# A transformer-like layer on eight cores: how the adaLN shift and scale sums reach the feature partitions

### What is the reference?

```python
def ada_params(cond, w_ada, b_ada):
    mod = jax.nn.silu(cond) @ w_ada + b_ada
    shift, scale, gate = jnp.split(mod, 3, axis=-1)
    ...
# one layer
shift, scale, gate = ada_params(c, w_ada, b_ada)          # latent tokens
cshift, cscale, cgate = ada_params(c_ctx, w_ada, b_ada)   # context tokens
h  = rms_norm(x, norm_g) * (1.0 + scale) + shift
hc = rms_norm(ctx, norm_g) * (1.0 + cscale) + cshift
z  = h @ w_in                                             # 1024 features in, 3584 out
...                                                       # gMLP unit, neighbourhood attention
new_x = x + gate * (concat(out_a, out_b) @ w_out)
```

### What does the change do?

`pick`, a 128 x 2 matrix with 0.5 on the partitions of the two conditions in every strip, goes, with the two VectorE instructions that built it. `turn_mods` no longer multiplies a 128 x 128 block of the copied sums with `pick` (which selects, adds the four strips and halves in one step); it transposes the whole block into bank 4. VectorE then adds the four strips of each column (`tensor_reduce`, 128 x 4 results from 16 columns of the bank, for one j), and `make_cols` reads those sums from SBUF. The halving moves into ScalarE's copy.

```diff
@@ mod_places
-        at = 4 * GROUPED[group_of(j)].index(j)
-        return banks[:, B_MOD, at:at + 2], banks[:, B_MOD, at + 2:at + 4]
+        places = sorted(other % 3 for other in GROUPED[group_of(j)])
+        at = 2 * places.index(j % 3) * P
+        return banks[:, B_MOD, at:at + 2 * P].rearrange("p (s q c) -> p s c q", s=2, q=QUADS)[:, :, 0:2, :]
@@ turn_mods (TensorE)
-                if i == 0:
-                    pe.wait_ge(pick_made, 1)
                 pe.wait_ge(mods_taken, i + 1)
                 ...
                         at = (2 * places.index(j % 3) + s) * P
-                        last = nc.tensor.matmul(mod_places(j)[s], mod_part[i % 2][:, at:at + P], pick[:],
-                                                start=True, stop=True)
+                        last = nc.tensor.transpose(banks[:, B_MOD, at:at + P], mod_part[i % 2][:, at:at + P], ident[:])
                 last.then_inc(mods_turned, 1)
@@ take_mods (ScalarE)
-                nc.scalar.activation(mod_part[j % 2][:, part], banks[:, B_MOD, part], ACT.Copy).then_inc(mods_taken, 1)
+                nc.scalar.activation(mod_part[j % 2][:, part], banks[:, B_MOD, part], ACT.Copy, scale=0.5
+                                     ).then_inc(mods_taken, 1)
@@ make_cols (VectorE)
                 dve.wait_ge(mods_turned, group_of(j) + 1)
-                shift, scale = mod_places(j)
+                nc.vector.tensor_reduce(mod_sum[:, j % 2], mod_places(j), AX.X, ALU.add).then_inc(mods_folded, 1)
+                dve.wait_ge(mods_folded, j + 1)
+                shift, scale = (mod_sum[:, j % 2, s] for s in range(2))
                 nc.vector.tensor_scalar(b_col[:, :, j], shift, ...)
                 nc.vector.tensor_scalar(a_col[:, :, j], scale, ...).then_inc(cols_made, 1)
@@ VectorE, before its loop over j
-            dve.wait_ge(ident_ready, 1)
-            nc.vector.tensor_reduce(pick[:], ident[:].rearrange("p (q c) -> p c q", q=QUADS)[:, 0:2, :], AX.X, ALU.add
-                                    ).then_inc(picked, 1)
-            dve.wait_ge(picked, 1)
-            nc.vector.tensor_scalar(pick[:], pick[:], 0.5, None, ALU.mult).then_inc(pick_made, 1)
```

More of the change, by code:

```diff
@@ L151, in build_program @@
     scale1 = sb("scale1", [P, KT])
-    cond_tanh, pick = sb("cond_tanh", [P, 2 * KT]), sb("pick", [P, 2])
+    cond_tanh, mod_sum = sb("cond_tanh", [P, 2 * KT]), sb("mod_sum", [P, 2, 2, 2])
     gq = sb("gq_scaled", [P, 1])
@@ L224, in build_program @@
     ident_cleared, ident_ready, half_ready = sem("ident_cleared"), sem("ident_ready"), sem("half_ready")
-    consts_ready, cond_tanhed, cond_cleared, cond_made, picked, pick_made = (
-        sem(n) for n in ("consts_ready", "cond_tanhed", "cond_cleared", "cond_made", "picked", "pick_made"))
+    consts_ready, cond_tanhed, cond_cleared, cond_made, mods_folded = (
+        sem(n) for n in ("consts_ready", "cond_tanhed", "cond_cleared", "cond_made", "mods_folded"))
     mods_summed, mods_taken, mods_turned, cols_made = (
```

### Where does the old version spend its time?

The page is one execution under the profiler, slowest core; times in us unless marked ns, Lnnn a source line. Parts: engine busy times, 40 slices in busy tenths (PEclk is TensorE's granted clock), DMA queues, the critical chain, the costliest instruction groups (busy, mean ns, idle before and its releaser), DMA issues.

```text
span 384.9 us, 6072 instructions; the slowest of 8 cores (380.3 to 384.9 us)
## 1 busy us (share of the span) xinstructions
PE 372.6 (97%) x2242; PEld 305.6 (79%) x2242; DVE 201.6 (52%) x454; ACT 171.4 (45%) x357; POOL 98.9 (26%) x93
## 2 busy tenths in 40 slices
PE   8699999999999999999999999999999899999996
PEld 8486677888888888888888888878787788788885
DVE  1355566685666604679314784543566566313322
ACT  3234236662545413625434912454697677602200
POOL 2100000432222001052550530007369856100000
PEclk9769999999999999999999999999999999999999
DMA  7998764349777443873729337314466673603022
GB/s 196 308 320 262 242 213 157 98 149 212 175 150 170 102 143 80 302 220 73 250 71 285 118 111 203 110 49 126 148 182 196 188 219 106 217 5 110 27 92 100
DMA packets 40642, 62.41 MB, mean 162 GB/s; under 512 B 17604, under 2 KB 22212, under 8 KB 39588
## 3 DMA queue, kind: packets, MB, share of 16 engines
q1 hardware_dynamic: 40612, 62.02, 54.3%
HBM read 57.29 MB, written 7.01 MB: 167 GB/s over the span
## 4 chain that ended last, share of the span: by engine, by line
PE 80%; issue 9%; POOL 6%; DMA 3%; DVE 1%; ACT 0%; SPq 0%; POOLq 0%; DVEq 0%
PE banks L305 21%; PE banks L306 21%; PE banks L307 21%; POOL bias L550 4%; PE banks L834 3%; PE banks L812 3%; DMA x_T<-x_first 3%; PE banks L650 2%; PE banks L799 2%; PE banks L610 2%; POOL act_lo L569 1%; PE banks L628 1%; PE banks L776 1%; PE banks L663 1%; DVE squares_T L1266 1%
## 5 line engine op out<-in xcount | busy, mean ns | idle before, releaser
L305 PE MATMUL banks<-act_hi,w_a 128*128 128x512 f32 x160 | 63.4, 396 | 0.0
L307 PE MATMUL banks<-act_hi,w_a 128*128 128x512 f32 x160 | 62.4, 390 | 0.0
L306 PE MATMUL banks<-act_lo,w_a 128*128 128x512 f32 x160 | 62.3, 390 | 0.0
L923 ACT ACTIVATE w_a<-w_raw 128x512 fp32r<-128x512 f32 x64 | 38.2, 628 | 38.3 <-DMA w_raw<-weights 24.6
L1182 DVE TENSOR_TENSOR w_a<-w_raw,w_a 128x512 fp32r<-128x512 f32 x52 | 34.2, 687 | 38.7 <-ACT w_a L923 38.7
L550 POOL TENSOR_TENSOR bias<-mask,bias 128x440 f32<-128x440 f32 x32 | 36.2, 1146 | 15.1 <-DMA bias<-bias_tables 15.1
L305 PE MATMUL banks<-w_a,act_hi 128*128 128x512 f32 x96 | 38.7, 403 | 0.0
L516 POOL TENSOR_TENSOR h_rstd<-h_meansq,minus_half 128x8 f32<-128x8 f32 x14 | 23.9, 1710 | 54.1 <-DVE h_meansq L1224 54.1
L306 PE MATMUL banks<-w_a,act_hi 128*128 128x512 f32 x96 | 37.6, 392 | 0.0
L307 PE MATMUL banks<-w_a,act_lo 128*128 128x512 f32 x96 | 37.5, 391 | 0.0
L1465 DVE CUSTOM_DVE_ANT_0 scores<-banks,bias 128x696 f32<-128x696 f32 x32 | 28.0, 879 | 18.1 <-PE banks L799 13.0
(11 more groups left out here) (126 smaller groups left out, 684.6 us busy)
## 6 DMA issues: line engine op xcount, KB each, us to landing
w_raw<-weights SPq DMA_DIRECT2D x72, 256.0 KB, 4.2
mod_blocks<-w_mod SPq DMA_DIRECT2D x8, 1024.0 KB, 9.0
bias<-bias_tables SPq DMA_DIRECT2D x32, 220.0 KB, 3.6
w_gate<-w_gate SPq DMA_DIRECT2D x8, 512.0 KB, 6.3
x_t<-x_rows SPq DMA_DIRECT2D x6, 512.0 KB, 5.7
x_cols<-x_columns SPq DMA_DIRECT2D x6, 512.0 KB, 8.6
v_win<-v_rows SPq DMA_DIRECT2D x12, 240.0 KB, 4.8
v_rows<-v_sb SPq DMA_DIRECT2D x32, 80.0 KB
```

Source lines behind the costliest of these rows:

```text
L305: nc.tensor.matmul(bank, left[0], right[0], start=first, stop=False)
L306: nc.tensor.matmul(bank, left[0], right[1], start=False, stop=False)
L307: return nc.tensor.matmul(bank, left[1], right[0], start=False, stop=last)
L923: nc.scalar.activation(w_slot(n)[:, 0, :], raw[n % RAW][:], ACT.Copy).then_inc(w_hi, 1)
```

### How fast was the old version?

| | before |
|---|---|
| median of 3 runs | 385.79 us |
| the profiled execution | 386.75 us, its slowest core's span 384.9 us |
| spans of the eight cores | 380.3 to 384.9 us |
| busy in the span | TensorE 97%, VectorE 52%, ScalarE 45%, GpSimd 26% |
| the chain that ended last | 80% TensorE, 9% issue, 6% GpSimd, 3% DMA, 1% VectorE |
| 10 to 20 us: TensorE busy, VectorE busy, granted clock | 6.15 us, 3.41 us, 0.76 |
| 20 to 30 us | 10.00 us, 5.79 us, 0.73 |
| 30 to 40 us | 10.00 us, 5.77 us, 1.00 |
| 40 to 50 us | 10.00 us, 4.94 us, 1.00 |
| VectorE idle until ScalarE had rounded a block of key weights, 20 to 66 us | 17.3 us, in five waits |

### What happened to the run time?

New time over old: 0.9953, so close to no change.

| | before | after |
|---|---|---|
| median of 10 runs | 385.58 us | 383.14 us |
| ratio, 95% interval | | 0.9953 [0.9935, 0.9972] |
| the profiled execution; span of its slowest core | 386.75; 384.9 us | 382.87; 381.0 us |
| spans of the eight cores | 380.3 to 384.9 us | 379.7 to 381.0 us |
| TensorE, VectorE busy on that core | 372.6, 201.6 us | 369.4, 203.4 us |

The kernel is faster by 0.47%, which is 1.8 us, with the interval 1.1 to 2.5 us. The medians, which also hold one disturbed run each, lie 2.4 us apart; the ratio leaves those out and is the number to go by. (One correction to the description of the kernel: the early value tiles are three, not four, so each block j has seven accumulators and 21 matmuls. No sum hangs on it.)

What follows compares the result with a forecast made beforehand. The prediction took TensorE's matmuls, the turning among them, to bound the first 66 us, with VectorE's work hidden in slack. 385.8 us less 1.3 gave 384.6 us, range 382.6 to 387.2, with 0.97 for within 2%.

Steps and rivals of the forecast that it cites:

- The turning sits on TensorE's chain, so a shorter one shortens the kernel: First 66 us: TensorE always has work once products of h begin; a shorter turn_mods shortens the kernel by what it saves.
- Products 3.36 us, transposes 2.1 us, 1.3 us saved: turn_mods on TensorE, five groups: products with pick 3.36 us, sixteen transposes 2.1 us; about 1.3 us leaves the chain.
- What makes a transpose cheap: turn_mods on TensorE: a product with pick is recorded as two instructions, a full-width transpose as one, 0.11 us at full clock.
- VectorE's reduction costs nothing: block 0 has 1.0 us of slack: make_cols: 0.25 us per reduction; block 0's act_lo ended at 23.49 us, TensorE's second warm-up at 24.49, so it fits.
- Later VectorE idles 17 us, so none of it is on the chain: After block 0: VectorE idles 17 us, so the added reductions were expected to put nothing on the chain.
- The other side, 388 us: Every make_cols 0.3 us late, TensorE waits eight times, 0.4 us net, longer slow-clock stretch: 388 us, within 2%; no own chance.
- The sum: Whole kernel: 385.8 us less 1.3 us saved on TensorE's turning, so 384.6 us.

### Why was the prediction right, with one term missing and one step wrong?

The main cause: in the four groups of modulation sums that are turned between TensorE's products, a transpose is one TensorE instruction where a float32 product is two, and TensorE is what the kernel waits for there. That takes 1.6 us of the 1.8 us measured (383.14 us after; ratio 0.9953 [0.9935, 0.9972]); the other 0.2 us is not placed. It was shown both ways. With the product back in the four later groups the gain was gone (ratio to the kernel before 1.0001 [0.9990, 1.0012]); with it back in the first group alone the gain stayed (0.9964 [0.9948, 0.9979]).

- *The turning sits on TensorE's chain, so a shorter one shortens the kernel.* Right. The stretch from the first product of h to the spreading of the fifth tile's rstd took 46.97 us on the lowest core before and 45.38 after.
- *Products 3.36 us, transposes 2.1 us, 1.3 us saved.* Right in the prices of the later groups, with a term missing. At the full clock these went from 2.71 us (0.34 + 3 x 0.79) to 1.54 us (0.22 + 3 x 0.44), 1.17 us. The missing term: the product of h right behind each group took 0.34 us and now takes 0.23 us, which every other one takes. Four times 0.11 us makes 1.6 us with it, the measured change of the stretch. The row stood right behind the turns in the chain of before; the sum took the operation's own row and not its neighbour's. The remaining 0.13 us of the 1.3, for the first group, can't be found in the profiles: the first product of h starts at 21.5 us before and 21.4 us after, by the median of the cores.
- *What makes a transpose cheap.* The prediction counted instructions, one against two, and this holds. With each transpose written as a float32 product of the same size into the same place, four turns took 0.89 us in eight instructions instead of 0.44 us in four, and the ratio to the kernel before was 0.9987 [0.9975, 0.9999]. The trace has 0.10 us for each instruction of the two-column product, though its weight load is 128 columns and its stream two, so the narrow result saved little. That the load sets the pace is the likely reason, and was not tried. The Trainium skill, TensorE: Matmul & The Clock Gate, section "LDWEIGHTS (loading the stationary operand)", says that a load's time goes with its columns, P/1.2 ns; as an estimate from it, 128 columns take 107 ns. The pace in the trace, 0.10 us, is near it; the record of one such load lasts 0.19 us.
- *VectorE's reduction costs nothing: block 0 has 1.0 us of slack.* The price was near, 0.20 us measured for the 0.25 us forecast. The slack was wrong. It was read on the slowest core, whose second warm-up ran at the reduced clock (3.62 us). At the full clock it takes 1.95 us, and then TensorE waits for VectorE: after the change it waited 0.78 to 1.87 us on seven of eight cores. From ScalarE's copy of the first sums to the first product of h it was 4.52 to 4.54 us on all eight cores, 4.92 to 4.94 us with five more reductions in block 0, and 4.30 to 4.31 us where the first group had no reduction and TensorE waited. So the reduction costs 0.22 us there. The time can't show so little (0.9955 with the five more reductions against 0.9953).
- *Later VectorE idles 17 us, so none of it is on the chain.* The conclusion holds, since the stretch is as long as TensorE's pieces make it; the argument does not. With five more reductions (0.41 us) in each of the blocks 1 to 7 the stretch grew by 1.1 us, through waits at blocks 1 and 2. At block 1 0.33 us of the 0.41 us reached TensorE, so the slack is 0.08 us. The 17 us lie elsewhere in the stretch, and a sum of idle time says nothing of the tightest place.
- *The other side, 388 us: TensorE waits eight times, about 0.4 us net of the saving, and a longer slow-clock stretch follows.* The eight waits didn't come, and their price was not what its own terms give: eight times 0.3 us less the 1.3 us saved is 1.1 us. The slow-clock stretch did come, on one core of eight: on core 2, the slowest of the profile, the granted clock fell from 1.00 to 0.50 for about 3.4 us right behind TensorE's wait of 1.87 us at block 0, and the stretch took 47.03 us where the other seven took 45.38 to 45.51. In all profiles of kernels with the first group transposed or as a full product five of ten cores with a wait of 1.86 us or more had this fall, and no core with a shorter one. Against it the clock that falls before the products begin came back earlier on most cores: it came back late on 2 of these 40 cores, and on 12 of 24 with the narrow product in the first group. That the wait brings the fall, and the transposes the earlier return, is not shown.

The sum came to 384.5 us, put down as 384.6; the ratio puts the time at 383.8 us and the median at 383.14. That it came so near is in part luck: 0.44 us of gain and 0.22 us of cost were both left out.

### What carries over to other kernels?

To turn a 128 x 128 float32 block on TensorE where TensorE is the limit, compare instructions and not result columns. Here a transpose, with a small reduction on VectorE, beat a product that selects and adds in one step by 0.09 us each, and by another 0.11 us on the matmul behind the group. Price the neighbour of a changed instruction as well as the instruction. Look for slack at the one place where the two engines meet, on a core at each clock level, and not in an engine's total of idle time.

### What did the runs show of the hardware?

- A float32 product with 128 weight columns costs TensorE nearly the same for 2 moving columns (0.198 us) as for 128 (0.222 us), and with 2 the next matmul pays 0.11 us more. After `sum_mods`, whose weight loads are 32 columns wide, the next product paid 0.43 instead of 0.23 us, in every kernel; why was not tried.
- The transpose was twice as fast as a float32 product of the same size, 0.11 against 0.222 us. The Trainium skill, TensorE: Matmul & The Clock Gate, section "Terms", calls the transpose mode four times faster for float32; the run with the full product decides, and it shows two.
- The record of a transpose lasts 272 ns, yet four of them take 0.44 us on the chain: durations of single TensorE records overlap, and only the spacing is a price. The same holds for VectorE: a reduction of 16 columns to 4 is recorded at 0.17 us, and five in a row, none of which waits for another, took 0.41 us more, 0.08 us each. With a wait for its result behind it, one took 0.20 us.
- TensorE's granted clock can fall again once it is full. On five cores it fell from 1.00 to 0.50 right behind a wait of 1.86 to 2.27 us at block 0, and the stretch behind it became 1.4 to 1.6 us longer than on the other cores (47.03 against 45.38 to 45.51 us in the changed kernel). Five other cores with such a wait kept the full clock.
